# Gated DeltaNet layer on eight cores: spread of the solved blocks at each group's end, the block solve in front of the row table on GpSimd, unit addition and decayed keys on VectorE

## The chip, the cores and the metric

One Trainium2 chip, 8 cores, one program on all. Core c computes the 64 tokens 64c to 64c+63 and is given a window of 512 tokens that ends with them, so no core waits for another. The metric is the device time in microseconds of the slowest core.

## The reference

One layer, float32, D=1024, 512 tokens: `x += gdn(rmsnorm(x))`, then `x += swiglu(rmsnorm(x))`, then a last RMSNorm. The mixer has 8 key heads of 128 and 16 value heads; a causal convolution of 4 taps and SiLU stand in front of q, k and v.

```python
L = where(strict, einsum('bnhid,bnhjd->bnhij', k_beta, kc) * decay, 0)
rhs = concatenate([v_beta, k_beta * exp(gc)[..., None]], -1)
u, w = split(triangular_solve(L + eye, rhs, lower=True, unit_diagonal=True))
def step(S, xs):                      # over the chunks
    v_new = u_i - w_i @ S
    o = (q_i * exp(g_i)) @ S + attn_intra @ v_new
    S = S * exp(g_last) + (k_i * exp(g_last - g_i)).T @ v_new
o = rmsnorm(o) * silu(z);  x = x + o @ w_out
```

## The kernel before

**Groups.** The mixer runs over 8 head groups g, each one key head with its two value heads (a = 0, 1), in chunks of 128 tokens (t = 0 to 3). For each head and chunk the inverse of I + A is built in levels. GpSimd solves the 16x16 diagonal blocks (`solve(g, part)`, 4 parts, 23 steps, operands of 64 partitions). TensorE then doubles the block size three times: `delta_rule(g)` has 8 halves, n = 2i + a. In a half TensorE multiplies with `pmat`, ScalarE copies the product to `yr` (L1468), and VectorE makes the next `pmat` from PSUM with a mask (L1826). After the halves come the windows: turning the result (L1101), keys of group g+2 (L913, L905), the residual (L1115), `fmat` on VectorE (L1844), values (L1124), the corrected inverse (L1133), and its sum `yfin` on VectorE (L1858).

**Beside the levels.** Each engine issues in the order written. TensorE's gaps are filled with the weight projections of coming groups (`project_kv`, L841, 24 steps in groups 0 to 5, 16 in group 6; the output projection L891 in group 7), a number fixed for each step by `FILL`. The chain over the chunks of group g-1 (`hop`: kinds k, z, s, o and turn) stands at fixed steps of group g (`HOP_AT`). VectorE has convolution taps after a half's other work (`beside_level`: values in halves 0 to 2, keys of g+2 in halves 5 to 7, L1671); ScalarE has the first tap of each, the exponentials of the decay table of group g+2 (`decay`, in halves `DECAY_HALVES`), the SiLUs, `decayed_keys` (L1398) and `take_a` (L1389) after halves 6 and 7.

**A and its blocks.** At the end of group g VectorE makes column factors for g+2 (L1688 to L1695) and A for g+2 (`times_decay`, L1704), then keeps the own decay (L1710, semaphore `dg_done`). SyncE's queue then loads the decay rows of g+3 into `dcmat` (L560), stores A to DRAM (`store_a`, L566), loads a weight tile and reads the 16x16 blocks back (`load_blocks`, L573). When they are solved, `store_solved` (L579) and `load_packed` (L584) bring them to `packed`, and VectorE's `spread_solved` (L1718) writes them into `pmat` for half 0 of the group. `unit_plus_n` (L542) adds the identity to A, from which `take_a` copies to `yr`; half 0 of a head needs `pm_done`, `ar_done`, `unit_made` and `yf_added`.

**GpSimd's order** is a loop over the weight units m (8 units were prepared by the first passes; from there 6 per group): each is split in a cast `whi` (L791) and a difference `wlo` (L793), which waits until TensorE has used unit m-3. Between units stand `mask_rows` (L532, L535; waits for the rows of the table), `unit_plus_n` and the parts of `solve`:

```python
g, part = divmod(m - 8, UNITS_GROUP)
elif g >= 0 and part == 1 and g + 2 < GROUPS: mask_rows(pool, nc.gpsimd, g + 2)
if g >= 0 and part == 3: unit_plus_n(pool, nc.gpsimd, g + 1)
elif g >= 0 and part >= 3: ... solve(g + 1, piece)   # (0, 1), (2,), (3,) after parts 3, 4, 5
```

VectorE's end of a group, before: `fmat` x2, `spread_solved(g+1)`, `column_factors`, `times_decay`, `keep_own_decay` (all g+2), hop o, `yfin` x2, evacuation.

## Time and profile before

| | |
|---|---|
| runs, us | 515.51, 520.87, 521.53; median 520.87 |
| profiled execution, us | 514.89, slowest core's span 513.1 |
| cores' spans, us | 499.2 to 513.1 |
| mean granted TensorE clock of the cores | 0.937 to 0.948 |
| busy, us (share): TensorE | 431.5 (84%) |
| VectorE, ScalarE, GpSimd | 256.4 (50%), 259.8 (51%), 237.8 (46%) |

All rows are of core 7, the slowest. Engines in rows: PE is TensorE (PEld its weight loads), DVE VectorE, ACT ScalarE, POOL GpSimd, SPq the queue of SyncE. An idle time in brackets names the instruction whose end released the engine. Group 0 begins near 86 us, groups 1 to 7 at 139.4, 183.8, 227.4, 271.1, 313.7, 357.9 and 398.6; the part behind the mixer begins near 446 us.

### The profile page before, as it was taken

To read this page: it belongs to the slowest core of one execution; us is meant where nothing else is said; L and a number is where in the kernel's file an instruction comes from. 1 tells how busy PE (TensorE), PEld (TensorE's weight loads), DVE (VectorE), ACT (ScalarE), POOL (GpSimd) and SP (SyncE) were. 2 spreads that over 40 slices of the span, in tenths; PEclk is the share of its full clock that TensorE was granted. 3 is DMA by queue.
4 is the path that set the end of the run, shared out by engine and by line. 5 is a ranking of instruction groups with operands and counts; after the bars stand their busy time and mean duration, and the time that the engine had idled before them with its cause. 6 is when DMAs were issued, how large, how long until landed. Compare 5 with 4: busy or idle time off the path is not lost.

```text
span 513.1 us, 7005 instructions; the slowest of 8 cores (499.2 to 513.1 us)
## 1 busy us (share of the span) xinstructions
PE 431.5 (84%) x2439; PEld 313.7 (61%) x2439; DVE 256.4 (50%) x530; ACT 259.8 (51%) x668; POOL 237.8 (46%) x323
## 2 busy tenths in 40 slices
PE   1999975487889978878978996887895999899996
PEld 1757544376778867667767885766784666333432
DVE  1973523952865466485648637558643535200000
ACT  3535632059445946864675694586356554112111
POOL 2441283985299549819946973993570000000000
PEclk9999998777888989999999998999997899999999
DMA  7995984043233255054224124103006949999990
GB/s 197 352 331 166 255 277 135 5 169 88 60 112 163 52 147 208 7 139 144 97 52 128 42 51 130 42 6 89 5 5 183 347 172 323 346 308 335 328 374 37
DMA packets 36083, 82.17 MB, mean 160 GB/s; under 512 B 18064, under 2 KB 27216, under 8 KB 32592
## 3 DMA queue, kind: packets, MB, share of 16 engines
q1 hardware_dynamic: 36048, 81.72, 49.1%
q8 instruction: 20, 0.33, 0.2%
q14 instruction: 15, 0.12, 0.1%
HBM read 76.70 MB, written 5.01 MB: 159 GB/s over the span
## 4 chain that ended last, share of the span: by engine, by line
PE 34%; POOL 21%; DVE 14%; DMA 13%; issue 6%; ACT 5%; POOLq 0%; SPq 0%; DVEq 0%; ACTq 0%
PE bank L1229 8%; PE bank L841 6%; POOL blk_t L703 6%; DMA dcmat<-decay_rows 5%; DMA packed<-solved 5%; PE bank L1250 4%; PE bank L891 3%; POOL blk_t L706 3%; PE bank L1090 3%; DVE amat L1704 3%; POOL amat L542 2%; DMA solved<-blk_x 2%; DVE qacc L1733 2%; POOL wlo L793 2%; DVE pmat L1718 2%
## 5 line engine op out<-in xcount | busy, mean ns | idle before, releaser
L1468 ACT CAST yr<-bank 128x256 fp32r<-128x256 f32 (+1 forms) x128 | 55.0, 481 | 87.2 <-PE bank L1090 87.0
L841 PE MATMUL bank<-h_hi,wlo 128*128 128x512 f32 x192 | 88.1, 459 | 10.6 <-DVE wlo L1585 9.0
L841 PE MATMUL bank<-h_lo,whi 128*128 128x512 f32 x192 | 79.8, 415 | 0.0
L841 PE MATMUL bank<-h_hi,whi 128*128 128x512 f32 x192 | 79.5, 414 | 0.0
L793 POOL TENSOR_TENSOR wlo<-wraw,whi 128x512 fp32r<-128x512 f32 x47 | 63.2, 1345 | 3.8
L1083 PE MATMUL bank<-pmat,yr 128*128 128x128 f32 x192 | 33.4, 299 | 31.6 <-DVE pmat L1826 17.7
L791 POOL CAST whi<-wraw 128x512 fp32r<-128x512 f32 x47 | 30.4, 646 | 63.0 <-PE bank L841 40.8
L1083 PEld LDWEIGHTS bank<-pmat,yr 128*128 128x128 f32 x192 | 29.5, 204 | 42.8 <-DVE pmat L1826 22.5
L841 PEld LDWEIGHTS bank<-h_hi,wlo 128*128 128x128 f32 x192 | 39.5, 206 | 17.5 <-issue 10.1
L1671 DVE SCALAR_TENSOR_TENSOR va<-raw,cols,va 128x512 f32<-128x512 f32 x48 | 43.8, 966 | 7.1 <-ACT va L1372 7.1
L1090 PE MATMUL bank<-yr,pmat 128*128 128x256 f32 (+1 forms) x256 | 45.7, 304 | 1.0 <-DVE pmat L1826 1.0
L841 PEld LDWEIGHTS bank<-h_hi,whi 128*128 128x128 f32 x192 | 38.9, 203 | 9.4
L841 PEld LDWEIGHTS bank<-h_lo,whi 128*128 128x128 f32 x192 | 39.7, 207 | 4.7 <-issue 0.2
L1090 PEld LDWEIGHTS bank<-yr,pmat 128*128 128x128 f32 x256 | 37.7, 208 | 4.0 <-DVE pmat L1826 3.0
L1844 DVE SCALAR_TENSOR_TENSOR fmat<-bank,cst 128x512 fp32r<-128x512 f32 x16 | 11.1, 691 | 47.7 <-PE bank L1115 47.7
L532 POOL COPY qhat<-dcmat 128x128 f32<-128x128 f32 x7 | 3.6, 515 | 66.0 <-DMA dcmat<-decay_rows 66.0
L703 POOL TENSOR_TENSOR blk_t<-blk_a,blk_x 64x64 f32<-64x64 f32 (+3 forms) x40 | 32.8, 826 | 2.1
L1671 DVE SCALAR_TENSOR_TENSOR kf<-raw,cols,kf 128x512 f32<-128x512 f32 x24 | 27.0, 1126 | 12.1 <-ACT kf L1381 11.9
L1826 DVE TENSOR_TENSOR pmat<-bank,cst 128x512 fp32r<-128x512 f32 x48 | 32.2, 678 | 0.0
L1762 DVE SCALAR_TENSOR_TENSOR rbuf<-bank,gates,vn 128x128 f32<-128x128 f32 x48 | 14.6, 346 | 34.2 <-PE bank L994 21.8
L706 POOL TENSOR_TENSOR blk_t<-blk_t 64x64 f32<-64x64 f32 (+3 forms) x56 | 26.4, 471 | 4.4
L1229 PE MATMUL bank<-big,h 128*64 128x512 f32 x64 | 28.3, 595 | 0.0
(225 smaller groups left out, 860.8 us busy)
## 6 DMA issues: line engine op xcount, KB each, us to landing
big<-in_wide_tiles SPq DMA_DIRECT2D x6, 2048.0 KB, 14.1
wraw<-in_kv_tiles SPq DMA_DIRECT2D x23, 512.0 KB, 5.0
late<-in_ffn_tiles SPq DMA_DIRECT2D x5, 2048.0 KB, 15.2
big<-in_out_tiles SPq DMA_DIRECT2D x4, 2048.0 KB, 8.7
big<-in_ffn_tiles SPq DMA_DIRECT2D x4, 2048.0 KB, 10.1
dcmat<-decay_rows SPq DMA_DIRECT2D x8, 512.0 KB, 4.5
unsolved<-amat SPq DMA_DIRECT2D x8, 512.0 KB, 5.5
last<-in_ffn_tiles SPq DMA_DIRECT2D x2, 2048.0 KB, 12.6
```

The costliest lines, as they stand in the source:

```text
L703: nc.gpsimd.tensor_tensor(tmp, wide(first, shape), wide(second, shape), ALU.mult).then_inc(solve_step, 1)
L706: nc.gpsimd.tensor_tensor(out, first, second, ALU.add).then_inc(solve_step, 1)
L791: nc.gpsimd.tensor_copy(whi[slot][:, :, :], wraw[n % RAW_RING][:, ks, :]).then_inc(hi_ready, 1)
L793: nc.gpsimd.tensor_tensor(wlo[n % RAW_RING][:, ks, :], wraw[n % RAW_RING][:, ks, :], whi[slot][:, :, :].bitcast(F32), ALU.subtract).then_i ...
L841: mm = nc.tensor.matmul(bank[stream_bank(st)][:, :], w, r[:, k, :], start=(k == 0 and j == 0), stop=(k == KD - 1 and j == 2))
L1083: mm = nc.tensor.matmul(b4[a][:, t, :], yr[:, a, t, 1, :], pmat[:, a, t, :], start=True, stop=True)
L1090: mm = nc.tensor.matmul(dst, pmat[:, a, t, :], src, start=True, stop=True)
L1229: mm = nc.tensor.matmul(bank[c % 3][j * OWN:(j + 1) * OWN, 0:width], h2[:, k % HALF, k // HALF, :], slot[:, k, cols], start=(n == 0), stop ...
L1250: mm = nc.tensor.matmul(bank[Y_BANK][hf * OWN:(hf + 1) * OWN, :], acts[:, k0 + k, :], by_rows(slot)[:, k, hf * COLS:(hf + 1) * COLS], star ...
L1468: op = nc.scalar.copy(yr[:, a, 2 * hf:2 * hf + 2, 0:parts, :], pair[:, :, 0:parts, :])
L1671: nc.vector.scalar_tensor_tensor(out=acc, in0=src, scalar=cw[:, g, 1 + tile, j:j + 1], in1=acc, op0=ALU.mult, op1=ALU.add).then_inc(done i ...
L1826: nc.vector.tensor_tensor(pmat[:, a, :, :], b4[a][:, :, :], over_tiles(LEVEL0 + i - 1), ALU.mult).then_inc(pm_done, 1)
```

## The change

It makes five moves.

- `spread_solved(g+1)` stands behind the `yfin` sums instead of in front of `column_factors(g+2)`.
- On GpSimd, `solve(g+1)` parts 0 and 1 follow the unit that was part 2 of the group's count (one unit earlier than before); `mask_rows(g+2)` follows the next unit, with `solve` part 2 behind it, and part 3 follows the unit after that.
- `unit_plus_n(g+1)` leaves GpSimd for VectorE, after the other work of half 3. It still waits until A is stored.
- `decayed_keys(g)` leaves ScalarE (8 activations of 128x128) for VectorE (2 products of 128x512), in half 7 in front of the last key tap.
- On ScalarE the decays go from halves 2, 3 to 4, 5 (behind the first key tap), the table load and the first value SiLU from half 5 to 6, and `take_a` to the group's end in front of each `take_unit`.

Group 0's own solve and masks for groups 0 and 1 keep their places. No arithmetic and no transfer is added or left out.

```diff
--- before.py
+++ after.py
@@ -146,12 +146,13 @@
 
 HOP_AT = {("z", 0): "mid0", ("s", 0): "half1", ("k", 1): "start2", ("z", 1): "mid2", ("s", 1): "half3", ("k", 2): "start4",
           ("z", 2): "mid4", ("s", 2): "half5", ("k", 3): "start6", ("z", 3): "mid6", ("o", 3): "half7"}
-DECAY_HALVES = (2, 3)
+DECAY_HALVES = (4, 5)
+UNIT_HALF = 3
 DECAY_TILES = 2
 V_TAPS = (0, 1, 2)
 K_FIRST_TAP = 4
 K_TAPS = (5, 6, 7)
-SILU_HALF = 5
+SILU_HALF = 6
 SILU_HALF_LAST = 4
 SOLVE_STEPS = 23
 QUAD = 4 * (BASE + 1)
@@ -792,21 +793,22 @@
                 pool.wait_ge(hi_ready, m)
                 nc.gpsimd.tensor_tensor(wlo[n % RAW_RING][:, ks, :], wraw[n % RAW_RING][:, ks, :], whi[slot][:, :, :].bitcast(F32),
                                         ALU.subtract).then_inc(lo_ready, 1)
-                g, part = divmod(m - 8, UNITS_GROUP)
                 if m == 7:
                     mask_rows(pool, nc.gpsimd, 1)
-                elif g >= 0 and part == 1 and g + 2 < GROUPS:
-                    mask_rows(pool, nc.gpsimd, g + 2)
-                if g >= 0 and part == 3:
-                    unit_plus_n(pool, nc.gpsimd, g + 1)
-                if m == 7:
                     for part in range(4):
                         solve(0, part)
-                elif g >= 0 and part >= 3:
-                    last_units = range(part, UNITS_GROUP) if g == GROUPS - 2 else (part,)
-                    for unit in last_units:
-                        for piece in ((0, 1), (2,), (3,))[unit - 3]:
-                            solve(g + 1, piece)
+                g, part = divmod(m - 7, UNITS_GROUP)
+                if m > 9 and part == 3:
+                    for piece in range(2):
+                        solve(g + 1, piece)
+                elif m > 9 and part == 4:
+                    if g + 2 < GROUPS:
+                        mask_rows(pool, nc.gpsimd, g + 2)
+                    solve(g + 1, 2)
+                    if m == GROUPS * UNITS_GROUP - 1:
+                        solve(g + 1, 3)
+                elif m > 9 and part == 5:
+                    solve(g + 1, 3)
 
         @block.tensor
         def _(pe):
@@ -1388,16 +1390,6 @@
                     act.wait_ge(yr_done, (g - 1) * HALVES + 4 + a + 1)
                 nc.scalar.copy(yr[:, a, :, 1, :], amat[g % 2][:, a, :, :]).then_inc(ar_done, 1)
 
-            def decayed_keys(g, a):
-
-                act.wait_ge(ktok_copied, g + 1)
-                act.wait_ge(c_chain, g * 3 + 3)
-                if g > 0:
-                    act.wait_ge(sn_done, g * 3)
-                for t in range(NT):
-                    op = nc.scalar.activation(kdec[:, a, t, :], ktok[g % 2][:, t, :], ACT.Copy, scale=cd[:, g, a, t:t + 1])
-                op.then_inc(kdec_done, 1)
-
             def take_unit(g, a):
 
                 if g > 0:
@@ -1470,11 +1462,11 @@
                     for kind, t in HOP_AT:
                         if g > 0 and kind == "z" and HOP_AT[kind, t] == f"mid{n}":
                             hop(g - 1, kind, t)
+                    if n == K_FIRST_TAP and g + 2 < GROUPS:
+                        first_taps_k(g + 2)
                     if n in DECAY_HALVES and g + 2 < GROUPS:
                         for first in range(0, NT, DECAY_TILES):
                             decay(g + 2, DECAY_HALVES.index(n), first)
-                    if n == K_FIRST_TAP and g + 2 < GROUPS:
-                        first_taps_k(g + 2)
                     since = n - (SILU_HALF_LAST if is_last else SILU_HALF)
                     if since == 0 and not is_last:
                         act.preload_act_table_set(SILU_SET)
@@ -1485,10 +1477,6 @@
                         nc.scalar.activation(sz[:, :, :], sz[:, :, :], ACT.Silu).then_inc(sz_done, 1)
                         act.wait_ge(qconv_done, GROUPS)
                         nc.scalar.activation(qs[:, :, :], qacc[:, :, :], ACT.Silu).then_inc(qs_done, 1)
-                    if n >= HALVES - 2:
-                        decayed_keys(g, a)
-                        if not is_last:
-                            take_a(g + 1, a)
                 if g + 2 < GROUPS:
                     silu_k(g + 2)
                 if g == 0:
@@ -1518,6 +1506,7 @@
                     key_length(g + 2)
                 if not is_last:
                     for a in range(2):
+                        take_a(g + 1, a)
                         take_unit(g + 1, a)
                 if g > 0:
                     hop(g - 1, "turn", NT - 1)
@@ -1709,6 +1698,15 @@
 
                 nc.vector.tensor_tensor(dg[g % 3][:, a, :], ident[:, last_own], dcmat[:, a, NT - 1, last_own], ALU.add).then_inc(dg_done, 1)
 
+            def decayed_keys(g):
+
+                dve.wait_ge(ktok_copied, g + 1)
+                dve.wait_ge(c_chain, g * 3 + 3)
+                if g > 0:
+                    dve.wait_ge(sn_done, g * 3)
+                for a in range(2):
+                    nc.vector.tensor_tensor(kdec[:, a, :, :], ktok[g % 2][:, :, :], per_token(cd[:, g, a, :]), ALU.mult).then_inc(kdec_done, 1)
+
             def spread_solved(g):
 
                 dve.wait_ge(packed_in, 16 * (g + 1))
@@ -1815,6 +1813,10 @@
                     if n in V_TAPS:
                         for a in range(2):
                             convolve_v(g, a, CONV - 2 - V_TAPS.index(n))
+                    if n == HALVES - 1:
+                        decayed_keys(g)
+                    if n == UNIT_HALF and g + 1 < GROUPS:
+                        unit_plus_n(dve, nc.vector, g + 1)
                     if n in K_TAPS and g + 2 < GROUPS:
                         convolve_k(g + 2, CONV - 2 - K_TAPS.index(n))
 
@@ -1844,8 +1846,6 @@
                     nc.vector.scalar_tensor_tensor(out=fmat[:, a, :, :], in0=b4[2 + a][:, :, :], scalar=-1.0, in1=over_tiles(IDENT),
                                                    op0=ALU.mult, op1=ALU.add).then_inc(f_done, 1)
                 evac_with("window2")
-                if not is_last:
-                    spread_solved(g + 1)
                 if g + 2 < GROUPS:
                     column_factors(g + 2)
                     times_decay(g + 2)
@@ -1865,6 +1865,8 @@
                         nc.vector.tensor_tensor(vn[:, 1, ts, :], b4[1][:, ts, :],
                                                 nk[:, g, ts].unsqueeze(2).to_broadcast([P, ts.stop - ts.start, P]),
                                                 ALU.mult).then_inc(last_vn_done[1], 1)
+                if not is_last:
+                    spread_solved(g + 1)
                 evac_with("window4")
 
                 dve.wait_ge(qs_done, 1)
```

## Rows read from the trace of the kernel before

**Rows 1.** The page's section 4: shares of the chain that ended last, by engine.

```profile
PE 34%; POOL 21%; DVE 14%; DMA 13%; issue 6%; ACT 5%; POOLq 0%; SPq 0%; DVEq 0%; ACTq 0%
```

**Rows 2.** Windows: stretch, length, busy us (instructions) by engine, clock, DMA share, GB/s.

```profile
86.60:104.30 17.70, 8.68 (x34) 7.14 (x34) 17.70 (x40) 2.15 (x4) 14.90 (x16) 0.69 0.08 16
...
220.50:264.70 44.20, 38.01 (x233) 32.09 (x231) 26.81 (x54) 28.30 (x77) 30.79 (x41) 0.96 0.39 122
264.70:307.60 42.90, 37.43 (x238) 31.97 (x237) 27.25 (x54) 29.70 (x82) 30.74 (x41) 1.00 0.23 66
...
349.30:394.60 45.30, 36.48 (x218) 31.45 (x216) 25.00 (x52) 25.01 (x66) 20.90 (x31) 0.92 0.19 52
```

**Rows 3.** The chain in order of time: start us, us, what.

```profile
182.13 4.46 DMA dcmat<-decay_rows
...
215.06 2.91 DMA solved<-blk_x
217.99 2.53 DMA packed<-solved
...
383.34 3.73 DMA solved<-blk_x
387.08 7.54 DMA packed<-solved
```

**Rows 4.** Windows of line 1733 alone: stretch, length, VectorE busy us (instructions), clock, DMA.

```profile
88.40:98.70 10.30, 10.26 (x14) 0.83 0.08 12
...
98.70:101.00 2.30, 2.30 (x11) 0.52 0.00 0
```

**Rows 5.** TensorE's timeline: start us, us, instructions, idle before them and releaser.

```profile
104.33 1.12 PE L1083 MATMUL bank<-pmat,yr 128*128 128x128 f32 x4 [8.98 <-DVE pmat L1826]
...
183.82 0.80 PE L1083 MATMUL bank<-pmat,yr 128*128 128x128 f32 x4 [1.07 <-DVE yfin L1858]
...
197.03 0.66 PE L1083 MATMUL bank<-pmat,yr 128*128 128x128 f32 x4 [1.34 <-DVE pmat L1826]
...
214.75 0.66 PE L913 MATMUL bank<-cst,kf 128*128 128x128 f32 x4 [1.06 <-ACT kf L1337]
...
388.11 3.06 PE L1115 MATMUL bank<-xmat,amat 128*128 128x128 f32 x16 [1.51 <-ACT xmat L1499]
```

**Rows 6.** VectorE's timeline, same columns, at the ends of groups 1, 3 and 6.

```profile
177.86 1.25 DVE L1688 TENSOR_SCALAR s<-ksum 128x4 f32<-128x4 f32 x1
...
264.71 1.58 DVE L1718 TENSOR_TENSOR pmat<-packed,cst 128x512 fp32r<-128x512 f32 x2 [1.56 <-DMA packed<-solved]
266.22 0.16 DVE L1688 TENSOR_SCALAR s<-ksum 128x4 f32<-128x4 f32 x1
...
394.64 1.29 DVE L1718 TENSOR_TENSOR pmat<-packed,cst 128x512 fp32r<-128x512 f32 x2 [2.75 <-DMA packed<-solved]
```

**Rows 7.** Lines 542 and 1671: duration ns min/median/max, first and last start us.

```profile
L542 POOL TENSOR_TENSOR amat<-amat,cst x14: 1289/1722/1734, 96.1 to 368.5; 128x512 f32<-128x512 f32 x14
L542 DVE TENSOR_TENSOR amat<-amat,cst x2: 683/687/691, 56.9 to 57.5; 128x512 f32<-128x512 f32 x2
...
L1671 DVE SCALAR_TENSOR_TENSOR va<-raw,cols,va x48: 734/752/1773, 101.0 to 407.5; 128x512 f32<-128x512 f32 x48
```

**Rows 8.** ScalarE: line 1398's durations, and its timeline in group 6.

```profile
L1398 ACT ACTIVATE kdec<-ktok,cd x64: 384/393/417, 119.6 to 422.8; 128x128 f32<-128x128 f32 x64
...
387.47 1.07 ACT L1499 COPY xmat<-bank 128x512 f32<-128x512 f32 x2
```

**Rows 9.** SyncE's queue: issues of `blk_a`, and its times to landing.

```profile
89.92 0.62 SPq L573 DMA_DIRECT2D blk_a<-unsolved  x1
...
188.11 0.62 SPq L573 DMA_DIRECT2D blk_a<-unsolved  x1
...
358.16 0.62 SPq L573 DMA_DIRECT2D blk_a<-unsolved  x1
...
DMA to landing us min/median/max: 2.6/2.9/4.6
```

## The prediction

> **What bounds the kernel now.** I read the page first, then the chain of waits, then the timelines of single engines. TensorE is much the busiest engine, but the chain that ended last runs through it for 34% only, through GpSimd for 21%, VectorE for 14% and transfers for 13% [rows 1]. So a head group is a mesh of short waits, and an edit off TensorE can count. By stretch [rows 2]: the start of group 0 keeps TensorE busy 8.7 of 17.7 us, the one from group 2's end to group 3's 38.0 of 44.2 us, the one to group 6's end 36.5 of 45.3 us. The middle groups hold at most 6 us of idle TensorE each; the two ends hold more.
>
> In the middle one loop appears in the chain [rows 3]: the decay rows land (4.46 us), GpSimd masks them, adds the unit, solves, the blocks go out (2.91 us) and come back (2.53 us). It closes only just: in group 3 VectorE waited 1.56 us for the packed blocks [rows 6]; groups 2 and 4 are of this kind (1.0 and 3.4 us in the same view), groups 1 and 5 did not wait at all. Removing the loop alone therefore cannot pay much.
>
> A second thing is seen between VectorE and GpSimd. The query taps, 128x64 with both inputs in SBUF, took 10.26 us for 14 while GpSimd was busy with wide operations, and 2.30 us for 11 beside its small ones [rows 4]: 0.73 against 0.21 us. The 4-column L1688 took 1.25 us beside a GpSimd subtraction and 0.16 us without one; a value tap takes 0.75 us in the median and up to 1.77 us [rows 6, 7].
>
> The Trainium skill, page "SBUF — State Buffer", section "Who interferes with whom", states that a VectorE instruction with two SBUF inputs and a GpSimd instruction that reads SBUF exclude each other for the whole instruction, whoever comes first. By that rule, the trace agrees with 1.25 against 0.16 us; it speaks against giving VectorE two more such operations (rival B).
>
> **Start of group 0.** GpSimd waited for the second table of rows, then masked, split two weight units and added the unit from 88.5 to 98.7 us, just while VectorE ran the query taps; TensorE then idled 8.98 us for VectorE's mask product [rows 5]. After the change GpSimd splits its next unit at once (about 80 us) and waits for blocks issued at 89.92, landing 2.9 us later [rows 9], at 92.8. From 88.4 to 92.8 no GpSimd work is beside the taps: 4.4/0.21 = 20 of the 24 are done. The last four and the four value taps run beside the solve's small steps. The second half-level starts about 6 us sooner (3 to 7; 24 x (0.73-0.21) is above it, none below 3 as the additions alone left). Against it: at half 3 the unit addition for group 1 enters VectorE's queue, 2 x 0.69 us [rows 7] plus up to one GpSimd operation ahead of each; behind it stand the next mask product and the state update, for both of which TensorE waits. I take +1.5 (0 to 3). Group 0: **-4.5** (0 to -7).
>
> **Groups 1 to 5, what leaves.** The spread of the solved blocks (two products) moves behind the final sums. TensorE's half 0 needs only the first of them, so one, 0.7 us, leaves the path, and the factors, the decay products, the store of A, the next rows and the output row `of` all go 1.3 to 1.7 us earlier. Where groups 1 and 5 paid the long L1688 and a long second spread (1.25 against 0.16 us [rows 6], and some 0.4 us more for the spread) up to 1.5 us more can go; but GpSimd's cast and subtraction are released at that very moment and may now meet the small factor operations instead, so I take 1.7 in these two. Groups 2 to 4 lose their wait for the packed blocks (1.0, 1.6, 3.4) and the 0.7, and pay about 1.2 for that collision: 1.3 (group 2's long spread counted), 1.1, 2.9. Together -8.7. The solve covers this: blocks issued at 188.1 [rows 9] land at 191, T+7 if T is half 0 (183.8) [rows 5]; 5.5 us for parts 0 and 1, 2 for a unit, 3.6 for the masks, 4.6, 2 and 3.6 for the rest end near T+28, and 5.4 us of transfers near T+34, with the spread wanted at T+42. In SyncE's queue the two transfers of the solved blocks stand ahead of a weight tile, which so comes no later. If that cover of 8 us went, each us would be paid.
>
> **Groups 1 to 5, what comes in.** The unit addition at half 3 costs VectorE 1.4 us bare and 2.1 to 2.9 us in company. Ahead of it, the value taps of half 2 no longer meet GpSimd's unit additions (L542, 1.7 us each [rows 7]) but small steps, which gives back 0.9 of the 1.34 us that TensorE waited at half 3 [rows 5]. Net, half 4 starts +0.4 us late (-0.2 to +1.5). The decayed keys on VectorE in half 7 are two more such operations (no row of them; 2 x 0.69 of L542 on VectorE is nearest, up to 2 x 1.7). Behind them stands the last key tap; its SiLU on ScalarE, the key transposes that TensorE already waited 1.06 us for [rows 5] and the copies of x follow. ScalarE gives up 8 x 0.39 us less some overlap [rows 8] and two copies, but the tap takes their place as the last to arrive: +0.8 us (-0.6 to +2.1). Five times 1.2 is +6. Together with the above: **-2.7** (-11 to +6). The table load, moved to half 6, and the decays in halves 4 and 5 find ScalarE idle enough in a group of 28 busy us out of 44 [rows 2]; the copies of A now stand at the group's end, 1.2 us in front of a wait for the final sums, and cost nothing there.
>
> **Group 6.** It has no decays, rows or key taps for a later group. ScalarE's decayed keys and copies stood in front of the copies of x (387.47) and TensorE waited 1.51 us and then ran the residual in 3.06 us behind that gap, against 2.0 us in other groups [rows 5, 8]. They go; with half 4 at +0.9, the residual ends 2.6 us sooner. The blocks left at 383.34 and came back after 3.73 and 7.54 us, the latter issued with three 2 MB loads behind it [rows 3]. Now the solve starts when blocks issued at 358.16 land (361) [rows 9], ends near 376, and is back before these loads: the wait of 2.75 us [rows 6] goes, and 0.65 for the second spread. The copies of A add 0.6 ahead of the unit copies. **-5.4** (-3 to -7.5). Group 7: ScalarE's keys leave the front of one copy of x: **-0.3**.
>
> **Sum.** -4.5-2.7-5.4-0.3 = -12.9 us on the profiled execution's 514.9 (span 513.1 and 1.8 around it): 502.0. That run lay 1.2% under the median of the runs shown, 520.87; in proportion, 502.0 x 520.87/514.9 = **507.8**, say 508. The tail, TensorE's own, stays; its weight loads stand in SyncE's queue behind the last unit's use and the last blocks' return, both of which come sooner.
>
> **Rivals.** *B, the collisions eat it.* If each of the two pairs on VectorE meets a whole wide GpSimd operation (L542's 1.72 us, or the 2 us products of the solve), the costs coming in are 2.3 instead of 1.2 per group over six groups, and the gain at group 0 is 3: about -4, so 517, no change. For it: the long rows above; against it: the unit additions, two wide GpSimd operations in halves 2 and 3, are gone. *C, slower.* The masks now stand behind half of the solve, and ScalarE's decays (halves 4, 5) wait for them in front of the copies that feed the levels. I find the masks done at T+18 and wanted at T+19.8. Blocks landing after 4.6 instead of 2.9 us [rows 9] use that up; from there each us is paid in six groups. 5 us more cost 30, against the 13 gained: 532. Against it: it would need the store and the load of blocks both slow in every group. *D, more than forecast.* With half of the idle at each group's end gone, TensorE may keep its 2.4 GHz level where it fell to 1.2 GHz behind these gaps (granted 0.92 and 0.96 in two stretches, though 1.00 in the one to group 4's end, which begins with the same gap [rows 2]); about 1.7 us for each of four groups: 501. *E, the waits are only renamed*: the final sums wait for TensorE anyway; then 515.
>
> **How the numbers follow.** Forecast 0.57, B 0.2, E 0.08, C 0.05, D 0.1. 2% either way, 510.5 and 531.3, is about what a measurement here tells from no change. Of the forecast's own spread some three quarters lie under 510.5; with D that makes 0.54 faster, C gives 0.05 slower, the rest 0.41. All ends at once would be 495 to 523; eight in ten, 498 to 519.
>
> **What would show it.** No VectorE wait for packed blocks from group 1 on; the 24 query taps in about 6 us instead of 12.6 and TensorE's 8.98 us wait near 3; mask rows in GpSimd's timeline with no wait for the rows but some 8 us for blocks; L542 on VectorE at 0.7 to 1.4 us; the wait of TensorE for the state at half 4 near 0.5 us. Wrong would be: key SiLU over 1 us later after half 0 than before, L542 on VectorE near 2 us, or ScalarE waiting for masks.

## The result, and the profile after

The changed kernel takes **487.48 us** (median of 4 runs, 486.8 to 491.68) against 519.44 us for the kernel before (4 runs beside it): a ratio of **0.941, 95% interval 0.933 to 0.949**, so 6% faster. The forecast was 508 us with a range of 498 to 519: the sign was right, the size was not, and the time lies below the range. Some executions of any kernel here run in a slower state, with a lower granted clock on one die; the ratios and their intervals leave these out.

The profiled execution took 486.98 us (span 485.2 on core 7, the slowest in both kernels) against 514.9 us: 27.9 us less, where the sum said 12.9. The first lines to read are the page's shares of the chain that ended last; they answer to [rows 1].

```profile
PE 45%; DMA 15%; POOL 15%; DVE 14%; issue 5%; ACT 4%; SPq 1%; DVEq 0%; POOLq 0%; ACTq 0%
```

TensorE's share of the chain rose from 34% to 45%, GpSimd's fell from 21% to 15%. The waits for the decay rows and for the packed blocks are out of the chain in the middle groups. Another piece came in instead in groups 1 and 3, as the section "What came in" shows: store of A, blocks, half of the solve, masks and the split of a weight unit.

**By stretch.** Cut core 7's time at four marks of each group: TensorE's first product of halves 0, 1 and 4 (line 1083 before, 1085 after), and the end of VectorE's second residual (line 1844 before, 1846 after), all read in the two engines' timelines. Differences in us, after minus before:

| group | half 0 to 1 | half 1 to 4 | half 4 to residual | residual to next half 0 | sum | forecast |
|---|---|---|---|---|---|---|
| 0 | -2.47 | -5.99 | +3.52 | -1.31 | -6.2 | -4.5 |
| 1 | -1.58 | -2.43 | +1.95 | -2.14 | -4.2 | |
| 2 | -1.26 | -0.63 | +1.09 | -2.59 | -3.4 | |
| 3 | -1.26 | -0.55 | +1.38 | -2.59 | -3.0 | |
| 4 | +0.32 | -0.78 | +1.42 | -4.11 | -3.2 | |
| 5 | -1.26 | -0.88 | +1.13 | -3.16 | -4.2 | |
| 1 to 5 | **-5.0** | **-5.3** | **+7.0** | **-14.6** | **-17.9** | **-2.7** |
| 6 | -1.26 | +1.80 | -0.85 | -3.47 | -3.8 | -5.4 |

From group 7's half 0 to the end it is 114.3 us against 114.5 (-0.3, as forecast), and half 0 of group 0 starts 0.3 us later. The forecast's 2.7 us for groups 1 to 5 was -8.7 in the last stretch, +4 from half 4 on, +2 ahead of half 4, and nothing from half 0 to 1. Three of these four terms missed by 5 us and more, the fourth by 3. The last stretch is the same on the other cores: 5.35 or 5.36 us in groups 1 to 5 on all eight, for 7.5 to 9.5 before.

**The group's end.** VectorE's timeline of the kernel after, core 7, from group 2's second residual to group 3's half 0 (start us, us, instructions, idle before them and releaser):

```profile
207.85 0.69 DVE L1846 SCALAR_TENSOR_TENSOR fmat<-bank,cst 128x512 fp32r<-128x512 f32 x1 [0.20 <-PE bank L1117]
208.46 0.16 DVE L1677 TENSOR_SCALAR s<-ksum 128x4 f32<-128x4 f32 x1
208.65 0.18 DVE L1679 RECIPROCAL rc<-s 128x4 f32<-128x4 f32 x1
208.87 0.34 DVE L1681 TENSOR_TENSOR cc<-gates,rc 128x8 f32<-128x8 f32 x1
209.25 0.17 DVE L1684 TENSOR_TENSOR cd<-cc,gates 128x8 f32<-128x8 f32 x1
209.36 2.16 DVE L1693 SCALAR_TENSOR_TENSOR amat<-bank,cc,dcmat 128x128 f32<-128x128 f32 x8
211.44 0.35 DVE L1699 TENSOR_TENSOR dg<-cst,dcmat 128x64 f32<-128x64 f32 x2
...
211.97 1.28 DVE L1858 TENSOR_TENSOR yfin<-bank,yr 128x512 f32<-128x512 f32 x2
213.16 1.28 DVE L1716 TENSOR_TENSOR pmat<-packed,cst 128x512 fp32r<-128x512 f32 x2
```

And GpSimd's timeline of the same end:

```profile
208.58 0.61 POOL L792 CAST whi<-wraw 128x512 fp32r<-128x512 f32 x1 [1.07 <-PE bank L843]
209.27 1.29 POOL L794 TENSOR_TENSOR wlo<-wraw,whi 128x512 fp32r<-128x512 f32 x1
213.17 1.75 POOL L792 CAST whi<-wraw 128x512 fp32r<-128x512 f32 x1 [2.61 <-PE bank L843]
```

Line 1677 takes 0.16 us and not 1.25 [rows 6], there is no wait for the packed blocks, and both spreads take 1.28 us. GpSimd's cast starts 0.73 us after the second residual did. The four smallest operations start at 0.61, 0.80, 1.01 and 1.39 us: of these only line 1681 meets the cast and is stretched (0.34 us for 0.17), and line 1684 falls between the cast and the difference. The difference falls beside line 1693, whose eight operations take 2.16 us here as in every group end read for this study, with or without GpSimd beside them: one of their two large inputs lies in the matmul bank. The next cast meets the two spreads, and it is GpSimd that is stretched (1.75 us for 0.61).

**The start of the next group.** TensorE's timeline of the kernel before at group 2's end; the row that follows is of the kind of [rows 5], half 0 after 1.07 us for `yfin`:

```profile
226.04 0.33 PE L1043 MATMUL bank<-cst,of 128*128 128x128 f32 x1 [2.05 <-DVE of L1793]
227.45 0.63 PE L1083 MATMUL bank<-pmat,yr 128*128 128x128 f32 x4 [1.07 <-DVE yfin L1858]
```

TensorE's timeline of the kernel after: a half of group 0, then in group 2 the wait for the key SiLU, and the next half 0.

```profile
96.77 0.66 PE L1085 MATMUL bank<-pmat,yr 128*128 128x128 f32 x4 [3.59 <-DVE pmat L1828]
...
203.78 0.66 PE L915 MATMUL bank<-cst,kf 128*128 128x128 f32 x4 [1.83 <-ACT kf L1339]
...
213.90 0.66 PE L1085 MATMUL bank<-pmat,yr 128*128 128x128 f32 x4 [0.76 <-DVE pmat L1716]
```

The 2.05 and 1.07 us of idle TensorE have become 0.76. The windows of core 7 show what that does to the clock (stretch, length, busy us by engine, granted clock, DMA share, GB/s). Before, half 0 to 1 of group 2:

```profile
183.80:188.90 5.10, 5.08 (x22) 4.45 (x22) 3.93 (x7) 3.26 (x7) 2.18 (x2) 0.67 0.84 280
```

After, the same 22 products, and then the whole of group 2:

```profile
173.60:177.50 3.90, 3.82 (x22) 3.24 (x23) 3.89 (x7) 3.32 (x7) 2.47 (x2) 1.00 0.98 266
...
173.66:213.90 40.24, 36.12 (x225) 30.23 (x226) 30.17 (x59) 25.43 (x68) 29.61 (x39) 1.00 0.42 129
```

A granted clock of 0.67 is a mixture of 1.2 and 2.4 GHz; behind the shorter gap the stretch runs at 2.4 GHz throughout. Over all seven groups (half 0 of group 0 to half 0 of group 7) the eight cores were granted 0.90 to 0.92 before and 0.95 to 0.97 after. TensorE was busy 37.4 of 43.6 us in group 2 before; it is now busy 36.1 of 40.2.

**What came in.** VectorE's timeline of the kernel after in group 2: the value taps of half 2, the unit additions, the decayed keys, the last key tap.

```profile
182.09 1.41 DVE L1660 SCALAR_TENSOR_TENSOR va<-raw,cols,va 128x512 f32<-128x512 f32 x2
...
184.92 1.64 DVE L543 TENSOR_TENSOR amat<-amat,cst 128x512 f32<-128x512 f32 x2
...
198.59 3.35 DVE L1708 TENSOR_TENSOR kdec<-ktok,cd 128x512 f32<-128x512 f32 x2
201.86 1.21 DVE L1660 SCALAR_TENSOR_TENSOR kf<-raw,cols,kf 128x512 f32<-128x512 f32 x1
```

The taps take 1.41 us where the kernel before has 2.87 for the same two; the unit additions are nearly bare; the decayed keys are not.

A third thing came in that no term of the sum names. In the kernel before, TensorE never waited for GpSimd's split of a weight unit on this core. Now it does, 11.2 us in groups 0 to 5: 0.98 and 5.45 us in group 0, 1.89 each in groups 1 and 3, 0.3 each in groups 2, 4 and 5. TensorE's timeline in group 3, the window that follows this wait, and two pieces of the chain that leads to it:

```profile
240.46 0.47 PE L843 MATMUL bank<-h_hi,wlo 128*128 128x512 f32 x1 [1.89 <-POOL wlo L794]
```

```profile
240.46:249.16 8.70, 8.70 (x49) 7.95 (x50) 3.82 (x5) 5.71 (x17) 7.28 (x8) 0.80 0.26 43
```

```profile
212.19 6.85 DMA unsolved<-amat
...
238.72 1.61 POOL wlo L794
```

The chain runs from the store of A through the blocks, half of the solve, the masks (3.0 us) and one more step of the solve to the split. From the blocks on GpSimd is idle nowhere in it, and TensorE, which has used up its units, waits and then runs 8.7 us at a granted clock of 0.80. In groups 1 and 3 the wait for the key SiLU is gone for it. On the eight cores these waits come to 3.6 to 14.2 us a core within the groups, against none on any core before.

### The profile page after: what moved, and what is told of

It reads as the page before. It is cut to its first block, busy times and chain, and to the rows that moved or that the text cites. A ratio compares the mean times of both kernels' runs of the same rounds, so it can differ in the third digit from the quotient of the medians.

```text
span 485.2 us, 6949 instructions; the slowest of 8 cores (477.7 to 485.2 us)
## 1 busy us (share of the span) xinstructions
PE 422.1 (87%) x2439; PEld 304.8 (63%) x2439; DVE 271.0 (56%) x560; ACT 240.3 (50%) x604; POOL 227.8 (47%) x309
## 4 chain that ended last, share of the span: by engine, by line
PE 45%; DMA 15%; POOL 15%; DVE 14%; issue 5%; ACT 4%; SPq 1%; DVEq 0%; POOLq 0%; ACTq 0%
PE bank L843 11%; PE bank L1231 8%; DMA unsolved<-amat 5%; POOL blk_t L704 4%; PE bank L1252 4%; DMA dcmat<-decay_rows 3%; PE bank L1092 3%; DMA wraw<-in_kv_tiles 3%; DVE amat L1693 3%; PE bank L1117 3%; PE bank L893 2%; POOL blk_t L707 2%; POOL dcmat L536 2%; POOL wlo L794 2%; PE bank L1085 2%
## 5 line engine op out<-in xcount | busy, mean ns | idle before, releaser
L843 PE MATMUL bank<-h_hi,wlo 128*128 128x512 f32 x192 | 85.8, 447 | 22.0 <-POOL wlo L794 11.8
L843 PE MATMUL bank<-h_lo,whi 128*128 128x512 f32 x192 | 77.7, 404 | 0.0
L792 POOL CAST whi<-wraw 128x512 fp32r<-128x512 f32 x47 | 37.4, 796 | 50.4 <-PE bank L843 28.6
L843 PEld LDWEIGHTS bank<-h_hi,wlo 128*128 128x128 f32 x192 | 37.6, 196 | 29.9 <-issue 20.7
L1092 PE MATMUL bank<-yr,pmat 128*128 128x256 f32 (+1 forms) x256 | 42.8, 290 | 0.5 <-ACT yr L1460 0.5
L1660 DVE SCALAR_TENSOR_TENSOR va<-raw,cols,va 128x512 f32<-128x512 f32 x48 | 38.9, 863 | 3.4 <-ACT va L1374 3.4
L843 PEld LDWEIGHTS bank<-h_lo,whi 128*128 128x128 f32 x192 | 38.0, 198 | 4.3 <-issue 0.2
L1092 PEld LDWEIGHTS bank<-yr,pmat 128*128 128x128 f32 x256 | 35.1, 195 | 3.8 <-DVE pmat L1828 1.9
L707 POOL TENSOR_TENSOR blk_t<-blk_t 64x64 f32<-64x64 f32 (+3 forms) x56 | 30.7, 549 | 4.4
L1760 DVE SCALAR_TENSOR_TENSOR rbuf<-bank,gates,vn 128x128 f32<-128x128 f32 x48 | 14.6, 346 | 30.3 <-PE bank L996 18.1
L1920 DVE TENSOR_TENSOR acts<-bank,sg 128x256 f32<-128x256 f32 (+1 forms) x6 | 2.4, 402 | 44.5 <-ACT sg L1545 44.5
```

Source lines behind the costliest of these rows:

```text
L707: nc.gpsimd.tensor_tensor(out, first, second, ALU.add).then_inc(solve_step, 1)
L792: nc.gpsimd.tensor_copy(whi[slot][:, :, :], wraw[n % RAW_RING][:, ks, :]).then_inc(hi_ready, 1)
L843: mm = nc.tensor.matmul(bank[stream_bank(st)][:, :], w, r[:, k, :], start=(k == 0 and j == 0), stop=(k == KD - 1 and j == 2))
L1092: mm = nc.tensor.matmul(dst, pmat[:, a, t, :], src, start=True, stop=True)
L1660: nc.vector.scalar_tensor_tensor(out=acc, in0=src, scalar=cw[:, g, 1 + tile, j:j + 1], in1=acc, op0=ALU.mult, op1=ALU.add).then_inc(done i ...
```

## The experiments

Twelve kernels, each a small edit of the changed kernel or of the kernel before. Each ran with runs of the kernel before on the same chip; the ratio is to these. The kernel before took 518.0 us beside the first four, 519.5 beside the next four and 516.4 beside the last four, so kernels from different fours are compared by ratio. "Spread" stands for `spread_solved`.

| kernel | made from | median us | ratio to before, 95% |
|---|---|---|---|
| spread in front again | after | 510.6 | 0.984 (0.979 to 0.989) |
| unit addition on GpSimd again | after | 482.4 | 0.931 (0.926 to 0.937) |
| decayed keys on ScalarE again | after | 490.4 | 0.945 (0.940 to 0.949) |
| last key tap ahead of the keys | after | 484.9 | 0.937 (0.933 to 0.941) |
| spread at the end alone | before | 491.2 | 0.945 (0.934 to 0.957) |
| order on GpSimd alone | before | 529.3 | 1.021 (1.013 to 1.029) |
| group ends filled, 22 products | before | 517.2 | 0.997 (0.992 to 1.001) |
| spread in front, GpSimd held | after | 495.9 | 0.955 (0.944 to 0.966) |
| spread and order | before | 496.3 | 0.961 (0.954 to 0.968) |
| group ends filled, 9 products | before | 509.3 | 0.984 (0.978 to 0.991) |
| unit on GpSimd, tap first | after | 476.0 | 0.920 (0.914 to 0.927) |
| the same, GpSimd held | after | 481.7 | 0.932 (0.926 to 0.938) |

### Which part carries the gain

**The spread back in front.**

```diff
                 evac_with("window2")
+                if not is_last:
+                    spread_solved(g + 1)
                 if g + 2 < GROUPS:
                     column_factors(g + 2)
 ...
-                if not is_last:
-                    spread_solved(g + 1)
                 evac_with("window4")
```

> The changed kernel with one part undone: the spread of the solved blocks stands in front of the column factors again. Theory P (the place of the spread is the main cause): the stretch from the last fmat to the next half 0 goes from 5.4 back to 7.5 to 8 us, and the first stretch of a group (half 0 to half 1) from 3.8 back to 5.1 us because TensorE's clock falls again behind the longer gap; six group ends, so some 14 + 7 us come back: about 508 us, ratio to before 0.978. Rival O (the order on GpSimd is the main cause, the packed blocks are early anyway): only the second spread product, 0.7 us, returns at each end: about 492 us, ratio 0.947.

It takes 510.6 us, as theory P had it: 1.6% under the kernel before, so nearly three quarters of the gain is gone with this one place. VectorE's timeline, core 2, at a group's end:

```profile
216.41 1.70 DVE L1716 TENSOR_TENSOR pmat<-packed,cst 128x512 fp32r<-128x512 f32 x2
218.03 1.25 DVE L1677 TENSOR_SCALAR s<-ksum 128x4 f32<-128x4 f32 x1
...
221.92 1.38 DVE L1699 TENSOR_TENSOR dg<-cst,dcmat 128x64 f32<-128x64 f32 x2
```

GpSimd's timeline beside it:

```profile
216.53 1.03 POOL L792 CAST whi<-wraw 128x512 fp32r<-128x512 f32 x1 [4.38 <-PE bank L843]
217.64 1.61 POOL L794 TENSOR_TENSOR wlo<-wraw,whi 128x512 fp32r<-128x512 f32 x1
...
221.83 1.26 POOL L794 TENSOR_TENSOR wlo<-wraw,whi 128x512 fp32r<-128x512 f32 x1
```

The second residual began at 215.80, so the cast starts 0.73 us later, exactly as in the kernel after. It now finds the spread, the difference behind it finds line 1677, and the next unit's difference finds the own decay of line 1699. Against the kernel after the rows are 0.42 us (spread 1.70 for 1.28), 1.09 (line 1677) and 1.03 (line 1699) longer, 2.54 together, and about 0.65 us for the place of the spread itself: 3.2. The stretch from the residual to half 0 grew from 5.36 to 8.53, which is 3.17. It does so in each of groups 1 to 5, and half 0 to 1 takes 5.1 to 6.4 us there for 3.5 to 3.8. What the trace shows is an exclusion: line 1677, with 4 columns, ends with GpSimd's 1.61 us difference and not 0.16 us after it began. The Trainium skill, page "SBUF — State Buffer", section "Who interferes with whom", states that who issues second is blocked until the first is done, and that an operation with a single SBUF input is free of this only outside the two-port modes; the trace agrees on both sides, with 1.25 for 0.16 us on VectorE and 1.75 for 0.61 us on GpSimd.

**The spread at the end, alone**, on the kernel before (the same move the other way round).

> The kernel before with one part of the change alone: the spread of the solved blocks behind the final sums. Undoing this part in the changed kernel gave back 23 of 31 us. Theory S (the parts are separate): it brings some 20 us here too, 499 us, ratio 0.962. Rival L (the loop): here the decay rows, masks, unit addition and solve still form the loop that closed late by 1 to 3 us in groups 2 to 4; since VectorE no longer waits for the packed blocks in front of the store of A, a period of 40 us finds the blocks 3 to 4 us late in front of half 0, and most of the gain turns into that wait: about 510 us, ratio 0.983.

It takes 491.2 us, ratio 0.945 against 0.941 for the whole change, more than theory S had. The last stretch is 5.36 in groups 1, 2, 4 and 5 of core 5 and 9.25 in group 3, where VectorE waits 3.80 us for the packed blocks: rival L's wait is real, but comes once and not in every group. So the move of four lines is enough for nine tenths of the gain; the rest of the change takes away the loop's odd wait and costs about as much elsewhere. Over the eight cores groups 1 to 5 together take 197 us here, 200 in the kernel after and 220 before.

**The order on GpSimd, alone**: `solve` in front of `mask_rows` as in the change, decays in halves 4 and 5, SiLU's table in half 6, the unit addition still on GpSimd right before the solve, keys and copies of A still on ScalarE, the spread in front.

```diff
+                if m > 9 and part == 3:
+                    unit_plus_n(pool, nc.gpsimd, g + 1)
+                    for piece in range(2):
+                        solve(g + 1, piece)
+                elif m > 9 and part == 4:
+                    mask_rows(pool, nc.gpsimd, g + 2)
+                    solve(g + 1, 2)
```

> The kernel before with the order on GpSimd alone (solve parts 0 and 1 one unit earlier and in front of the masks, decays in halves 4 and 5, table load in half 6; the unit addition stays on GpSimd directly in front of the solve, spread and keys stay). Theory S: the start of group 0 gains 4 to 6 us, the waits for packed blocks (1.0, 1.6, 3.4, 2.8 us) go, the collisions at the end stay: some 10 us, 509 us, ratio 0.98. Rival N: ScalarE now has decays, table load, keys and copies of A all in halves 4 to 7 and the key SiLU comes later by 2 us in six groups: 518 us, ratio 1.0.

529.3 us, 2.1% **slower** than the kernel before, where both the theory (509) and the rival (518) had it lower. Two rows say where, ScalarE's and TensorE's timelines on core 7:

```profile
354.44 1.27 ACT L1400 ACTIVATE kdec<-ktok,cd 128x128 f32<-128x128 f32 x4
```

```profile
356.80 1.12 PE L915 MATMUL bank<-cst,kf 128*128 128x128 f32 x4 [2.08 <-ACT kf L1339]
```

ScalarE has table, decays, keys and copies in front of the key SiLU, so half 4 to the residual takes 20.4 to 23.4 us for 18.4 to 19.4. And without the wait for the rows, the difference of GpSimd's second unit is free to meet line 1712 (the own decay: 1.37 us, 0.35 bare): the last stretch is 8.5 us in each of groups 1 to 5. Behind these gaps half 0 to 1 takes 6.0 to 6.5.

**Spread and order together**, still without the moves to VectorE:

> Two parts of the change together on the kernel before: spread at the end, and the order on GpSimd with the decays in halves 4 and 5; unit addition still on GpSimd, decayed keys and copies of A still on ScalarE in halves 6 and 7. Alone the spread gave 491.2 us and the order 529.3 us (before 519.5). Theory E (the collisions at the group's end are what made the order slow: 8.5 us there and a slow clock behind it): with the spread away the order costs at most ScalarE's queue in halves 6 and 7, 1 to 2 us in six groups, and saves the waits for packed blocks: 485 to 495 us, ratio 0.945. Rival A (the order is slow by itself, ScalarE's queue costs 3 us per group): the order's 10 us stay on top: 501 us, ratio 0.965.

496.3 us, 0.961, nearer to rival A's 0.965 than to theory E's 0.945. The spread gives 5.9% on top of the order too (1.021 to 0.961). Against the spread alone (0.945) the order costs some 8 us by the ratios, though the two intervals overlap; half 4 to the residual takes 20.5 to 22.8 us on core 1. The mean of this stretch over the eight cores and groups 1 to 5 tells what pays that back in the whole change: 19.2 us before, 18.6 with the spread alone, 21.8 here, 20.3 in the kernel after, and 20.1 in the two kernels that have the decayed keys back on ScalarE or the unit addition back on GpSimd. So the likely payer is the move of the copies of A to the group's end, which both of these keep; no kernel here moves the copies alone.

**The unit addition back on GpSimd**, in front of the solve, from the changed kernel:

```diff
-                    if n == UNIT_HALF and g + 1 < GROUPS:
-                        unit_plus_n(dve, nc.vector, g + 1)
 ...
                 if m > 9 and part == 3:
+                    unit_plus_n(pool, nc.gpsimd, g + 1)
                     for piece in range(2):
```

> The changed kernel with the unit addition back on GpSimd, directly in front of the solve's part 0. Theory P: there it runs while GpSimd waits for the blocks anyway, VectorE gets 1.6 us back between half 3 and half 4 (TensorE waited 0.6 us for the state there), so 3 to 5 us less: about 484 us, ratio 0.933. Rival U (taking wide additions off GpSimd was what removed the collisions with the value taps of halves 0 to 2): those taps go from 0.7 to 1.4 us each, TensorE's wait of 1.3 us at half 3 returns in six groups: about 495 us, ratio 0.953.

482.4 us, as theory P had it, 5 us under the changed kernel, though the two intervals touch (0.931, to 0.937; 0.941, from 0.933). Most of the reason is in group 6. VectorE's and TensorE's timelines of the kernel after there:

```profile
345.30 4.29 DVE L543 TENSOR_TENSOR amat<-amat,cst 128x512 f32<-128x512 f32 x2
```

```profile
350.76 0.96 PE L996 MATMUL bank<-state,kf 128*128 128x256 f32 x2 [3.02 <-DVE state L1773]
```

The additions there meet GpSimd's split of a unit and its widest solve step, and the state update stands behind them. Group 6 takes 36.9 us on core 7 of the kernel after and 32.9 us on core 2 without them, with 2.4 of the difference from half 1 to 4 and 1.6 behind half 4. The means over eight cores are 37.2 and 33.0. In groups 1 to 5 the periods are alike (39.3 to 41.6 against 39.5 to 40.6).

**The decayed keys back on ScalarE**, in halves 6 and 7:

```diff
-                    if n == HALVES - 1:
-                        decayed_keys(g)
 ...
+                    if n >= HALVES - 2:
+                        decayed_keys(g, a)
```

> The changed kernel with the decayed keys back on ScalarE behind halves 6 and 7 (the copies of A stay at the group's end). In the changed kernel the two products took 3.35 us on VectorE beside GpSimd, and TensorE waited 1.8 us for the key SiLU behind them. Theory P (this move cost what the prediction put down as costs): the wait goes to about 0.5 us, about 8 us less: 480 us, ratio 0.923. Rival K (ScalarE's load was the gain of this move): the key SiLU stands behind 2.6 us of ScalarE work again and nothing is won or a little lost: 488 to 492 us, ratio 0.94 to 0.947.

490.4 us, 2.9 more than the changed kernel: intervals overlap (0.940 to 0.949, 0.933 to 0.949), so this is no difference that can be told. It is what rival K had. Middle groups are even a little shorter (38.6 to 39.4 us on core 5, half 4 to residual 19.4 to 19.9), but group 6 takes 41.3 (means over eight cores: 41.3 for 37.2). So taking the 3.35 us of the two products off VectorE does not shorten the middle groups by more than 0.2 us (20.1 for 20.3 from half 4 to the residual, means over eight cores): ScalarE's work takes their place.

**The last key tap ahead of the decayed keys** on VectorE:

```diff
-                    if n == HALVES - 1:
-                        decayed_keys(g)
 ...
                         convolve_k(g + 2, CONV - 2 - K_TAPS.index(n))
+                    if n == HALVES - 1:
+                        decayed_keys(g)
```

> The changed kernel with the last key tap in front of the decayed keys on VectorE in half 7 instead of behind them. Theory P: the tap is done about 3 us sooner, the key SiLU too, and TensorE's wait of 1.8 us for it goes in groups 0 to 5, group 0 more: 10 us less, 477 us, ratio 0.918. Rival R (the residual and the refinement behind it wait for something else by then, the squares of the keys or the values): half of it at most, 483 us, ratio 0.93.

484.9 us, 0.937: near rival R's 483, and the interval (0.933 to 0.941) overlaps that of the changed kernel, so alone this is no gain that can be told. In groups 4 and 5 of core 7 half 4 to the residual falls from about 20 to 17.8, and then the last stretch rises from 5.36 to 7.2: the earlier residual meets GpSimd's differences at both ends, beside line 1677 (1.17 us for 0.16) and beside the two spreads (2.15 for 1.28). Some 2.3 us won, 1.84 given back.

### The clock, by itself

**Group ends filled.** To the kernel before, products of the unit matrix with itself are added in TensorE's idle time at the ends of groups 1 to 6, into a bank that nothing reads; they compute nothing that is used. First 14 ahead of the row `of` and 8 behind it:

```diff
                 fill("window4")
+                if 0 < g < GROUPS - 1:
+                    for n in range(14):
+                        nc.tensor.matmul(b4[3][:, n % NT, :], ident, ident, start=True, stop=True)
                 if g > 0:
                     hop(g - 1, "turn", NT - 1)
+                if 0 < g < GROUPS - 1:
+                    for n in range(8):
+                        nc.tensor.matmul(b4[3][:, n % NT, :], ident, ident, start=True, stop=True)
```

> The kernel before with 22 dummy products of 128x128 (identity by identity into a bank that is free then) in TensorE's idle time at the end of groups 1 to 6, 14 in front of the turn of the output row and 8 behind it. Nothing of the work is changed. Theory T (the first stretch of a group is long because TensorE's clock fell behind the idle 3 us): half 0 to half 1 goes from 5.1 to 3.8 us in the groups that paid it, about 6 us less: 513 us, ratio 0.988, granted clock 1.00 at the group starts. Rival W (this stretch waits for something else): 5.1 us stays, time unchanged or 1 us up.

517.2 us, no change. TensorE's timeline, core 7, shows why:

```profile
184.66 3.29 PE L1144 MATMUL bank<-cst 128*128 128x128 f32 x28
187.78 0.27 PE L1043 MATMUL bank<-cst,of 128*128 128x128 f32 x1
187.89 1.95 PE L1149 MATMUL bank<-cst 128*128 128x128 f32 x16
189.59 0.64 PE L1083 MATMUL bank<-pmat,yr 128*128 128x128 f32 x4
```

Each product is two rows of the trace, so the filling was twice too long: 5.2 us in a gap of about 3, and half 0 started 1.3 us late (last stretch 9.27 for 7.94 in group 3). But half 0 to 1 took 3.53 or 3.54 us in groups 2 to 6, for 5.1 in all of these but group 4 (3.51): the clock gave back 1.56 us where the filling took 1.3.

**The same with 6 and 3 products.**

> The kernel before with 9 dummy products (6 and 3) in TensorE's gap at the end of groups 1 to 6 instead of 22. The 22 took 5.2 us, held the clock (half 0 to half 1 3.5 instead of 5.1 us) and delayed half 0 by 1.3 us, for no change in all. Theory T: 9 take 2.1 us, fit into the gap of 3.1 us, and the clock holds in most groups: 1.5 us less in five groups, 511 us, ratio 0.985. Rival G: 1 us of gap is left in two pieces and the clock falls all the same: 519 us.

509.3 us, **0.984 (0.978 to 0.991)**: faster by 7 us through added work alone. Windows of core 4, half 0 to 1 of groups 3 and 5:

```profile
227.20:233.60 6.40, 6.39 (x21) 5.60 (x22) 4.95 (x7) 3.34 (x7) 4.00 (x4) 0.51 0.68 216
...
314.40:317.90 3.50, 3.50 (x22) 3.11 (x23) 2.73 (x6) 3.18 (x7) 0.89 (x2) 1.00 0.96 324
```

It does not hold the clock each time. Ahead of group 3's half 0 TensorE still idled 3.40 us in one piece, between the filling and the row `of`, and the stretch ran at 0.51 of full speed; ahead of group 5's it was 2.14 us and the stretch ran at 1.00. The 3.40 us have a cause of their own: there VectorE waited 4.55 us for the packed blocks. Group 6 fell too, to 5.09 us, behind only 1.29 and 0.41 us. In groups 2, 4 and 5 it took 3.51 to 3.53 us. Over the seven groups the eight cores were granted 0.92 to 0.96 (0.90 to 0.92 before). So the idle time at a group's end has a price beyond itself, and an edit that touches nothing else shows that the clock pays. One thing stays open: the split over the groups differs from core to core, and core 7 kept two stretches of 6.5 us.

### The collisions, by themselves

**The spread in front, but GpSimd held.** On the kernel with the spread back in front, GpSimd begins the second unit of a group only when the own decay is kept, so nothing of its split lies beside the spread and the small operations:

```diff
                     pool.wait_ge(units_used, m - RING + 1)
+                if m > 8 + UNITS_GROUP and (m - 8) % UNITS_GROUP == 1:
+                    pool.wait_ge(dg_done, 2 * ((m - 8) // UNITS_GROUP + 2))
```

> The changed kernel with the spread in front again (that alone gave 510.6 us) and, in addition, GpSimd's split of the weight unit that TensorE's fill releases at the group's end held back until VectorE has kept the own decay. Theory C (most of what the place of the spread costs are collisions: second spread 1.7 for 1.3, L1677 1.25 for 0.16, own decay 1.38 for 0.35): the end stretch goes from 8.5 to about 6 us and the clock holds in part, 12 to 18 us less: about 496 us, ratio 0.956. Rival D (the place itself, and what waits behind it in the queues, costs it): 508 us, ratio 0.98.

495.9 us for 510.6, as theory C had it. VectorE's timeline, core 5:

```profile
213.47 1.28 DVE L1718 TENSOR_TENSOR pmat<-packed,cst 128x512 fp32r<-128x512 f32 x2
214.67 0.16 DVE L1679 TENSOR_SCALAR s<-ksum 128x4 f32<-128x4 f32 x1
...
217.47 0.35 DVE L1701 TENSOR_TENSOR dg<-cst,dcmat 128x64 f32<-128x64 f32 x2
```

All three are bare: the last stretch is 6.0 us in groups 2 and 5 for 8.53, which is the 2.54 us of collisions, and 0.65 above the 5.36 of the kernel after. That 0.65 is net: 1.2 us of two spreads leave the front, 0.4 come back between the first sum and half 0, and 0.17 is the stretch of line 1681. Half 0 to 1 is back at 3.5 in most groups. So of the 3.17 us by which the old place lengthens the end, four fifths are collisions and one fifth is work. The hold has its own price: on the same core groups 1 and 6 end in 9.7 and 10.3 us, as VectorE waits 3.63 and 6.34 us there for packed blocks that come late.

### Beyond both kernels

**Unit addition on GpSimd and the tap first**, both edits above on the changed kernel:

> The changed kernel with both edits that gained alone: unit addition back on GpSimd in front of the solve (482.4 us) and the last key tap in front of the decayed keys (484.9 us, against 487.5). If they add up: 480 us, ratio 0.926. Rival: the sooner end of the levels meets GpSimd's split of the units at the group's end, as it did in two groups of the second kernel (7.2 instead of 5.4 us there), and it stays at 482 us.

**476.0 us, 0.920 (0.914 to 0.927)**: the fastest of the study, some 11 us under the changed kernel by the ratios, the intervals apart, and better than the 0.926 expected if the two gains add up. Groups 1 to 5 take 37.9 to 40.0 us on core 7, group 6 31.9 (36.9 in the kernel after). Collisions are left in some ends: VectorE's and GpSimd's timelines, core 5,

```profile
280.08 1.12 DVE L1678 TENSOR_SCALAR s<-ksum 128x4 f32<-128x4 f32 x1
...
285.70 2.21 DVE L1717 TENSOR_TENSOR pmat<-packed,cst 128x512 fp32r<-128x512 f32 x2
```

```profile
279.89 1.28 POOL L794 TENSOR_TENSOR wlo<-wraw,whi 128x512 fp32r<-128x512 f32 x1
...
285.50 1.27 POOL L794 TENSOR_TENSOR wlo<-wraw,whi 128x512 fp32r<-128x512 f32 x1
```

and where both stand, 0.96 us on line 1678 and 0.93 on the spreads, the last stretch is 7.2 and not 5.36.

**The same, with GpSimd's second unit held until the spread is done:**

```diff
+                if m > 8 + UNITS_GROUP and (m - 8) % UNITS_GROUP == 1:
+                    pool.wait_ge(pm_done, HALVES * ((m - 8) // UNITS_GROUP) + 2)
```

> The same with GpSimd's split of the second unit of each group held back until VectorE has spread the blocks, so that no GpSimd work is beside the end of a group. Theory C: the end stretch is 5.0 to 5.4 us in every group, none of 7.2; 2 us less in some groups: 477 us, ratio 0.92. Rival H: the held units come late, the solve starts later, and TensorE's fill waits for them in halves 3 to 5: 485 us, ratio 0.935.

481.7 us, slower than without the hold, and between theory C's 477 and rival H's 485. The ends are 6.2 us in nearly every group of core 6, neither 7.2 nor 5.36. The held unit no longer meets the spread (1.29 us for two), but the difference of the unit before it, which is not held, still meets the small operation. And at group 6's end VectorE waits. Two rows of its timeline, core 6, from the ends of groups 2 and 6:

```profile
200.25 1.17 DVE L1680 TENSOR_SCALAR s<-ksum 128x4 f32<-128x4 f32 x1
...
362.69 1.29 DVE L1719 TENSOR_TENSOR pmat<-packed,cst 128x512 fp32r<-128x512 f32 x2 [5.46 <-DMA packed<-solved]
```

The chain of waits runs back from it through the last blocks' transfers (3.83 and 9.51 us) to a solve that ended at 349: held early, late there. Group 6 takes 38.1 us (31.9 to 33.0 without the hold). This wait on GpSimd takes away one of the two collisions, 0.9 us in some groups, and pays for it with a wait of 5.46 us in the one group where the solve has no slack. Over the eight cores the mean end of groups 1 to 5 is 6.0 us with and without the hold.

## Why the prediction was wrong, step by step

**What bounds the kernel: right, but cut off too soon.** It named a mesh of short waits, the loop that only just closes, and the pairs of engines that exclude each other. All were seen. The sentence that removing the loop cannot pay much holds: the spread alone, with the loop kept, reaches 0.945 where the whole change reaches 0.941. One reading is loose: line 1688, set beside the rule on two SBUF inputs, has one tensor as input and belongs to the two-port modes of that section; the rows on two inputs are those of the query taps, 0.73 us against 0.21.

**Groups 1 to 5, what leaves: the step that failed.** It charged the ends with a new collision, "GpSimd's cast and subtraction [...] may now meet the small factor operations instead". The charge was about 1.2 us in each of groups 2 to 4, and in groups 1 and 5 about 0.5 (1.7 taken of 0.7 and 1.5), 4.6 in all, and the term came to -8.7. Without the charge its own parts make -13.3. Measured -14.6. The rows show 0.16, 0.18, 0.34 and 0.17 us for the four small operations, so each end has 0.17 us of collision and not 1.2. The other 1.3 us are long rows of the kernel before that the term left out: group 5's own decay took 1.23 us for 0.21 beside a second GpSimd difference, and group 3's first spread 0.98 for 0.68. It could have been read before. GpSimd's timeline of the kernel before, core 7, has this row at group 2's end, whose second residual began at 218.81:

```profile
219.54 0.61 POOL L791 CAST whi<-wraw 128x512 fp32r<-128x512 f32 x1 [2.59 <-PE bank L841]
```

The cast begins 0.73 us behind the second residual's start, before the change as after it, since TensorE's fill releases it and not VectorE. After the move the small operations run from +0.61 to +1.56 us, so the cast can hold up one of them by its own length of 0.61 us at most. The row that tips it is line 1693, 2.16 us in front of the next sensitive operation and itself untouched: it covers the whole difference, which is the longer of GpSimd's two. The direction of the lock was known; its timing was guessed, not laid out. Here a gain was written down as a loss.

**The clock, left outside the sum.** Rival D priced it right (1.7 us a group, for four groups; measured 1.26 to 1.58 in four of five, -5.0 together) and gave it 0.1. The reason for the low chance was a stretch to group 4's end at 1.00 behind a similar gap. That is one of five; the other four half 0 stretches took 5.1 us for the same 22 products, which the timeline before showed. It should have been a term of the sum: the collisions and the clock stand in series, since what shortens the gap frees the clock, and the small fill shows that the clock pays by itself (7 us, 0.984).

**Groups 1 to 5, what comes in: two errors that partly cancel, and one wait not seen.** Half 4 was to be 0.4 us late per group and came 1.1 early (-5.3 for +2). The taps fell by 1.46 us, the 1.34 us wait at half 3 went whole and not by 0.9, and the additions took 1.64 and left TensorE a wait of 0.56 for the state, as the text had it, where 1.3 or more was charged. In group 1 part of the -2.4 is clock again. From half 4 on +0.8 per group was too little: +7.0 for +4, though inside the range given for it (to +2.1 per group). The path named, the key tap behind the decayed keys, is that of groups 2, 4 and 5: the two products take 3.35 us beside GpSimd's (1.28 bare, in group 6), and TensorE's wait for the key SiLU went from 1.06 to 1.83 us. In groups 1 and 3 (+1.95 and +1.38) it was another: TensorE waited 1.89 us for GpSimd's split of a weight unit, which the sum put at nothing, and ran slower behind it. The prediction followed GpSimd's new order up to the blocks and the masks, but not up to the units that stand behind them.

**Group 0: -6.2 for -4.5, the first half as described, the rest luck.** The 24 query taps took 4.78 us for 12.58, and the 8.98 us wait became 3.59 where "near 3" was said. VectorE's and GpSimd's timelines of the kernel after:

```profile
88.68 4.78 DVE L1731 SCALAR_TENSOR_TENSOR qacc<-qraw,cols,qacc 128x64 f32<-128x64 f32 x24
```

```profile
98.74 0.84 POOL L722 TENSOR_SCALAR blk_a<-blk_a 64x256 f32<-64x256 f32 x1 [12.44 <-DMA blk_a<-unsolved]
```

But the blocks were issued at 94.55 us and not at 89.92, and GpSimd began at 98.7 and not at 92.8. That kept GpSimd off all 24 taps, and made it late for everything behind: ScalarE waited 2.64 and 1.06 us for the masks, and TensorE the 5.45 us for a split weight unit. From half 0 to 4 the group won 8.5 us and gave back 3.5 behind half 4 in this way, which no term named. That the sum came out near the forecast is chance.

**Group 6: -3.8 for -5.4.** The end was won (-3.5, the 2.75 us wait for the blocks and the spread's part), as said. The residual was to end 2.6 us sooner and ended 0.3 sooner. What was not seen is that the unit addition has no light neighbour there: 4.29 us for two, and TensorE waits 3.02 us for the state behind them. The prediction argued the unit's price from group 0's half 3 and the middle groups only. Without it this group drops by another 4.0 us.

**The rivals.** B (collisions eat the gain) is half right in its rows and wrong in its sum: the decayed keys did meet GpSimd's products in all middle groups and the unit additions did in group 6, but what came in over groups 1 to 5 was +1.7 us and not 2.3 in each. C came close: on this core the masks were done 18.4 to 20.1 us after half 0 in groups 1 to 5, against 19.8 wanted, and ScalarE waited 0.25 us for them in two of these groups and 3.7 in group 0, so nothing like 5 us in six groups. Its price mixed two scales: 30 less 13 on top of 520.9 is 538 and not 532. E is refuted, as the final sums did not wait for TensorE: the spread's place is worth 23 us (510.6 against 487.5) where E gave it nothing. The prediction spent most of its terms on the other four moves; the experiments give the move of the spread three quarters of the gain when it alone is undone, and nine tenths when it alone is made.

**What the sum would have been** with the two terms read right: -12.9, less 4.6 of collisions not met and 1.3 of long rows left out, less 5.0 of clock, is -23.8 of the 27.9 measured. The other 4.1 us are the net of misses both ways: -7.3 from half 1 to 4, +3.0 behind half 4, -1.7 in group 0, +1.6 in group 6, and 0.3 for a later start.
